# The gather half of a PEER layer: V rows summed by TensorE, token tile by token tile

## The diff under test

U gathers get a ring of 4 slots and V gathers a ring of 8. Units now run token tile by token tile (all 8 heads of tile 0, then of tile 1), fully unrolled. U gathers run two units ahead of V gathers (`LEAD = 2`), and the two are issued alternately. A V slot holds 4 picks of 32 tokens instead of one pick of 128; ScalarE rearranges the expert numbers for it. VectorE writes weight tiles (identity times share), TensorE multiplies them with the V slots and sums a whole token tile over its 8 heads in PSUM, and VectorE merges PSUM into `x1` once a tile.

```diff
-GATHERS = 8
-EARLY = 4
+U_RING = 4
+V_RING = 8
+GROUP = 32
...
+            for u in range(LEAD):
+                pool.wait_ge(unit_ids, u + 1)
+                for k in range(PK):
+                    gather_u(u, k)
...
+            pool.wait_ge(h2_ready, NT)
+            pool.wait_ge(small_full, U_late + 20 + 4 * NT)
+            for u in range(UNITS):
+                if u + LEAD < UNITS:
+                    pool.wait_ge(unit_ids, u + LEAD + 1)
+                pool.wait_ge(v_ids, u + 1)
+                for k in range(PK):
+                    if u + LEAD < UNITS:
+                        gather_u(u + LEAD, k)
+                    gather_v(u, k)
...
+            def spread_ids(u):
+
+                act.wait_ge(unit_ids, u + 1)
+                for g in range(4):
+                    for i in range(4):
+                        ins = act.activation(v_eid[i * GROUP:(i + 1) * GROUP, u, :, g],
+                                             eid[g * GROUP:(g + 1) * GROUP, u, 4 * i:4 * i + 4], ACT.Copy)
+                ins.then_inc(v_ids, 1)
...
-                for k in range(PK):
-                    i = t * UNIT_ROWS + PK + k
-                    slot = landed(i)
-
-                    dve.wait_ge(slot_free, h * (NT * UNIT_ROWS) + i)
-                    dve.scalar_tensor_tensor(x1[:, t, :], slot, share[:, t, k:k + 1],
-                                             x1[:, t, :], ALU.mult, ALU.add).then_inc(slot_free, 1)
+                if u >= 2:
+                    dve.wait_ge(v_free, 4 * (u - 1))
+                for g in range(4):
+                    tokens = slice(g * GROUP, (g + 1) * GROUP)
+                    for i in range(4):
+                        ins = dve.tensor_tensor(
+                            weight[i * GROUP:(i + 1) * GROUP, u % 2, :, g, :],
+                            ident[tokens, tokens].unsqueeze(1).broadcast_to([GROUP, 4, GROUP]),
+                            share[tokens, u, 4 * i:4 * i + 4].unsqueeze(2).broadcast_to([GROUP, 4, GROUP]), ALU.mult)
+                ins.then_inc(weighed, 1)
+
+            def merge(t):
+
+                dve.wait_ge(v_free, 4 * PH * (t + 1))
+                for i, ps in enumerate(((A, B), (small, pair_d))[t]):
+                    cols = x1[:, t, i * 2 * BANK:(i + 1) * 2 * BANK]
+                    dve.tensor_tensor(cols, cols, ps[:, :, :].rearrange("p b n -> p (b n)"),
+                                      ALU.add).then_inc(merged, 1)
...
+            ticked_dots(0, 0, 4)
...
+            top_experts(1, two_dots)
+            ticked_dots(0, 8, 4)
...
+            top_experts(2, two_more)
+            for u in range(1, UNITS):
+                some_dots(u, 0, 4)
+                weights_of(u - 1)
...
+                if u + LEAD < UNITS:
+                    top_experts(u + LEAD, four_dots)
...
+                some_dots(u, 12, 4)
+                if u == PH + LEAD:
+                    merge(0)
+            weights_of(UNITS - 1)
+            merge(1)
...
+            pe.wait_ge(small_free_act, sf_act_l + 4 + 4 * NT)
+            for u in range(UNITS):
+                t, h = u // PH, u % PH
+                pe.wait_ge(weighed, u + 1)
+                for q in range(4):
+                    n = PK * u + 4 * q
+                    for g in range(4):
+                        pe.wait_ge(v_landed[(n + g) % V_RING], ((n + g) // V_RING + 1) * 16)
+                    for c in range(4):
+                        ps = ((A, B), (small, pair_d))[t][c // 2]
+                        for g in range(4):
+                            ins = pe.matmul(ps[g * GROUP:(g + 1) * GROUP, c % 2, :], weight[:, u % 2, q, g, :],
+                                            v_slots[:, (n + g) % V_RING, c * BANK:(c + 1) * BANK],
+                                            start=h == 0 and q == 0, stop=h == PH - 1 and q == 3)
+                    ins.then_inc(v_free, 1)
```

More of the change, by code:

```diff
@@ L229, in hybrid_block @@
     yt_lo = sb("yt_lo", [P, 4, T], F32R)
+    UNITS = NT * PH
     top[0] = r_after_y
@@ L247, in hybrid_block @@
     q_act_lo = sb("q_act_lo", [P, KC, T], F32R)
-    sc_first = sb("sc_first", [P, 2 * (PH + 1), NK])
-    sc_u = sb("sc_u", [P, 2, NK])
+    sc_first = sb("sc_first", [P, 2 * PH, NK])
     top_v = sb("top_v", [P, 2, PK])
@@ L253, in hybrid_block @@
     cand = sb("cand", [P, PK, PK])
-    pair_v = sb("pair_v", [P, PK])
     pair_i = sb("pair_i", [P, PK], U32)
@@ L259, in hybrid_block @@
     part = sb("part", [P, 2, PK])
[L260 to L263, removed]
+    pair_v = sb("pair_v", [P, UNITS, PK])
+    g_max = sb("g_max", [P, UNITS])
+    g_sum = sb("g_sum", [P, UNITS])
     g_inv = sb("g_inv", [P, 1])
[L265 to L268, removed]
+    eid = sb("eid", [P, UNITS, PK], U32)
+    gate = sb("gate", [P, UNITS, PK])
+    dots = sb("dots", [P, UNITS, PK])
+    gelu = sb("gelu", [P, UNITS, PK])
     assert top[0] <= r_after_y
     top[0] = r_late
-    sc = [sc_first, sb("sc_last", [P, 2 * (PH + 1), NK])]
+    sc = [sc_first, sb("sc_last", [P, 2 * PH, NK])]
+    v_eid = sb("v_eid", [P, UNITS, PK // 4, 4], U32)
+    weight = sb("weight", [P, 2, PK // 4, 4, GROUP])
+    share = sb("share", [P, UNITS, PK])
     top[0] = r_act
-    slots = sb("slots", [P, GATHERS, D])
-    assert EARLY * D * 4 <= 2 * KC * T * 4
-    assert top[0] <= r_bc and most[0] <= nc.sbuf_usable_end, most[0]
+    u_slots = sb("u_slots", [P, U_RING, D])
+    v_slots = sb("v_slots", [P, V_RING, D])
+    assert U_RING * D * 4 <= 2 * KC * T * 4
+    assert top[0] <= r_after_bc and most[0] <= nc.sbuf_usable_end, most[0]
     with ExitStack() as ctx:
@@ L346, in hybrid_block @@
         h2_ready = sem("h2_ready")
-        sc_padded = sem("sc_padded")
-        unit_sc = sem("unit_sc")
         unit_ids = sem("unit_ids")
@@ L351, in hybrid_block @@
         gate_exp = sem("gate_exp")
-        gathered = [sem(f"gathered{i}") for i in range(GATHERS)]
-        slot_free = sem("slot_free")
+        u_landed = [sem(f"u_landed{i}") for i in range(U_RING)]
+        v_landed = [sem(f"v_landed{i}") for i in range(V_RING)]
+        u_free = sem("u_free")
+        v_free = sem("v_free")
+        v_ids = sem("v_ids")
         shared = sem("shared")
         gelued = sem("gelued")
+        weighed = sem("weighed")
+        merged = sem("merged")
         stored = sem("stored")
@@ L389, in hybrid_block @@
         SCORES_AT = 0
-        UNIT_ROWS = 2 * PK
-        def slot_of(i, early):
-            return i % EARLY if early else (i + EARLY) % GATHERS
+        LEAD = 2
         def gate_loads(trips, k):
@@ L507, in _ @@
                         full_block(d * (2 * KP) + (base + k * KP), k * KP, w, d * (2 * BANK) + k * BANK)
-            sp.wait_ge(slot_free, PH * NT * UNIT_ROWS)
             for t in range(NT):
+                sp.wait_ge(merged, 2 * (t + 1))
                 sp.dma_start(out[0, t * P:(t + 1) * P, :], x1[:, t, :]).then_inc(stored, 16)
@@ new lines, in gather_u, with gather_v @@
+            def gather_u(u, k):
+                n = PK * u + k
+                if n >= U_RING:
+                    pool.wait_ge(u_free, n - U_RING + 1)
+                    pool.sem_inc(pool_passed, 1)
+                pool.indirect_dma_start(u_slots[:, n % U_RING, :], None, peer_u[0],
+                                        bass.IndirectOffsetOnAxis(ap=eid[:, u, k:k + 1], axis=0)
+                                        ).then_inc(u_landed[n % U_RING], 16)
+            def gather_v(u, m):
+                n = PK * u + m
+                if n >= V_RING:
+                    pool.wait_ge(v_free, (n - V_RING) // 4 + 1)
+                    pool.sem_inc(pool_passed, 1)
+                pool.indirect_dma_start(v_slots[:, n % V_RING, :], None, peer_v[0],
+                                        bass.IndirectOffsetOnAxis(ap=v_eid[:, u, m // 4, m % 4:m % 4 + 1], axis=0)
+                                        ).then_inc(v_landed[n % V_RING], 16)
@@ L629, in _ @@
             pool.wait_ge(w_used, n_pq)
-            for t in range(NT):
-                gather(0, t, True)
+            for u in range(LEAD):
+                pool.wait_ge(unit_ids, u + 1)
+                for k in range(PK):
+                    gather_u(u, k)
             pool.wait_ge(w_used, n_all)
-            with pool.Fori(1, PH) as h:
-                for t in range(NT):
-                    gather(h, t, False)
+            pool.wait_ge(h2_ready, NT)
+            pool.wait_ge(small_full, U_late + 20 + 4 * NT)
@@ L893, in _, with unit_softmax @@
                     x1_turn(2 * (b - 1) + X1_AT.index(k))
[L894 to L903, removed]
+            def unit_softmax(u):
+                act.wait_ge(top_ready, u + 1)
+                act.activation(gate[:, u, :], pair_v[:, u, :], ACT.Exp, bias=g_max[:, u:u + 1],
+                               accum_out=g_sum[:, u:u + 1]).then_inc(gate_exp, 1)
+            def spread_ids(u):
[5 more added lines that the diff above has]
+                ins.then_inc(v_ids, 1)
             def query_scores(b):
@@ L920, in _ @@
```

(94 more changed lines are left out.)

## What the kernel has to compute

```python
s1, i1 = lax.top_k(sc[..., 0, :], 16)
s2, i2 = lax.top_k(sc[..., 1, :], 16)
top_s, pos = lax.top_k(cand_s, 16)            # 16 of the 256 sums
eid = jnp.take_along_axis(cand_i, pos, axis=-1)
gate = jax.nn.softmax(top_s, axis=-1)
act = gelu(einsum('bthkd,btd->bthk', peer_u[eid], h))
x = x + einsum('bthk,bthkd->btd', gate * act, peer_v[eid])
```

## Baseline

| what | value |
|---|---|
| median of 3 runs | 2766.89 us (2762.41 to 2767.75) |
| profiled execution: span | 2763.9 us |
| profiled execution: VectorE busy | 2181.4 us, 79% |
| TensorE busy | 1378.2 us, 50% |
| GpSimd busy | 1095.1 us, 40% |
| gather queue (q0) | 541.10 MB, 48.8% of 16 engines' span |

### Its profile

How to read it: one execution, slowest core, us unless ns; L and a number is a source line. 1 busy time by engine, 2 the same in 40 slices (tenths; PEclk the granted TensorE clock), 3 DMA queues, 4 the chain that set the end, 5 groups by cost and what they waited for, 6 DMA issues and landing times.

```text
span 2763.9 us, 26883 instructions
## 1 busy us (share of the span) xinstructions
PE 1378.2 (50%) x8087; PEld 1221.7 (44%) x8087; DVE 2181.4 (79%) x2799; ACT 756.9 (27%) x1081; POOL 1095.1 (40%) x622
## 2 busy tenths in 40 slices
PE   7899999999999999999860000000000000000000
PEld 6799888988988988978860000000000000000000
DVE  5888546566566566575789899999999999999998
ACT  4456455545545545545430000000000000000000
POOL 1000011001001001040137876777777777777774
PEclk9799999999999999999985555555555555555555
DMA  5244555555555555565689999999999999999998
GB/s 181 77 152 152 167 168 166 148 172 167 148 171 167 149 169 167 151 211 189 234 327 371 377 421 400 391 409 403 379 402 391 396 403 400 389 389 398 401 403 319
DMA packets 209723, 765.40 MB, mean 277 GB/s; under 512 B 18776, under 2 KB 53904, under 8 KB 143248
## 3 DMA queue, kind: packets, MB, share of 16 engines
q0 software_dynamic: 74432, 541.10, 48.8%
q1 hardware_dynamic: 134832, 223.61, 26.0%
q10 hardware_dynamic: 416, 0.16, 0.0%
HBM read 762.70 MB, written 2.10 MB: 277 GB/s over the span
## 4 chain that ended last, share of the span: by engine, by line
PE 45%; DVE 42%; issue 8%; DMA 2%; POOL 2%; ACT 1%; DVEq 0%; ACTq 0%; POOLq 0%; SPq 0%
DVE x L1395 18%; DVE slots L1373 16%; PE accA L1462 5%; PE accA L1463 5%; PE accA L1464 5%; PE accB L1462 4%; PE accB L1464 4%; PE accB L1463 4%; PE accB L1454 3%; PE accB L1456 3%; PE accB L1455 3%; PE small L1472 1%; POOL slots L624 1%; PE pair_d L1454 1%; PE pair_d L1456 1%
## 5 line engine op out<-in xcount | busy, mean ns | idle before, releaser
L965 DVE TENSOR_TENSOR w_lo<-w_raw,w_hi 128x1024 fp32r<-128x1024 f32 (+1 forms) x420 | 521.2, 1251 | 348.5 <-ACT w_hi L648 346.9
L1395 DVE SCALAR_TENSOR_TENSOR x<-slots,share,x 128x2048 f32<-128x2048 f32 x256 | 602.1, 2352 | 21.7 <-DMA slots<-in_peer_v_dram,eid 9.9
L624 POOL DMA_INDIRECT slots<-in_peer_v_dram,eid x256 | 524.2, 2048 | 212.0 <-DVE dots L1373 130.2
L624 POOL DMA_INDIRECT slots<-in_peer_u_dram,eid x256 | 466.6, 1823 | 298.2 <-PE accB L1456 116.2
L1373 DVE CUSTOM_DVE_ANT_0 slots<-slots,h 128x2048 f32<-128x2048 f32 x256 | 572.6, 2287 | 13.5 <-DMA slots<-in_peer_u_dram,eid 9.1
L648 ACT ACTIVATE w_hi<-w_raw 128x1024 fp32r<-128x1024 f32 (+1 forms) x420 | 441.1, 1057 | 411.1 <-PE accB L1464 139.7
L946 ACT ACTIVATE gelu<-dots 128x16 f32<-128x16 f32 x16 | 3.5, 216 | 1230.7 <-DVE dots L1373 1230.7
L580 POOL TENSOR_TENSOR y_skip<-x_tok,per_head_g 128x512 f32<-128x512 f32 x16 | 24.2, 1535 | 473.5 <-ACT x_tok L855 473.5
L1462 PE MATMUL accA<-w_hi,act_hi 128*128 128x512 f32 x352 | 143.8, 409 | 6.8 <-DVE act_lo L1011 3.6
L1454 PE MATMUL accB<-act_hi,w_hi 128*128 128x256 f32 x512 | 145.0, 283 | 1.3 <-ACT ya L814 1.3
L1456 PE MATMUL accB<-act_hi,w_lo 128*128 128x256 f32 x512 | 144.8, 283 | 0.0
(11 more groups left out here) (356 smaller groups left out, 3515.0 us busy)
## 6 DMA issues: line engine op xcount, KB each, us to landing
w_raw<-in_w_in_dram SPq DMA_DIRECT2D x168, 512.0 KB, 3.5
w_raw<-in_w_in_dram SPq DMA_DIRECT2D x128, 256.0 KB, 3.5
w_raw<-in_w_o_ssm_dram SPq DMA_DIRECT2D x64, 512.0 KB, 3.8
w_raw<-in_w_o_attn_dram SPq DMA_DIRECT2D x32, 512.0 KB, 4.0
w_raw<-in_w_out_dram SPq DMA_DIRECT2D x32, 512.0 KB, 4.2
w_raw<-in_w_peer_q_dram SPq DMA_DIRECT2D x32, 512.0 KB, 4.1
w_raw<-in_w_uq_dram SPq DMA_DIRECT2D x8, 512.0 KB, 5.5
w_raw<-in_w_ukv_dram SPq DMA_DIRECT2D x8, 512.0 KB
```

What stands on the lines that cost most here:

```text
L624: pool.indirect_dma_start(slots[:, slot, :], None, table, bass.IndirectOffsetOnAxis(ap=eid[:, t, k:k + 1], axis=0)).then_inc(gathered[slot ...
L965: dve.tensor_tensor(w_lo[:, slot, :, 0:w], w_raw[:, slot, :, 0:w], w_hi[:, slot, :, 0:w].bitcast(F32), ALU.subtract).then_inc(lo_split, 1)
L1395: dve.scalar_tensor_tensor(x1[:, t, :], slot, share[:, t, k:k + 1], x1[:, t, :], ALU.mult, ALU.add).then_inc(slot_free, 1)
```

## Forecast, written ahead of the run

The prediction took the DMA queue, no longer VectorE, to bound the gather phase: 1480 us until V gathers start, 1224 us for 480 gathers and 20 us of tail give 2724; it predicted 2725 us, range 2688 to 2788.

## On the chip

New time over old: 0.9851, so faster.

The changed kernel takes 2723.6 us (2721.7 to 2728.21, 4 runs) against 2766.73 us (4 runs, the three of the table above and one more), a ratio of 0.9851 with a 95% interval of 0.9837 to 0.9864. The forecast was 2725 us. The profiled execution has a span of 2720.0 us.

The account below looks back on a forecast made before the run.

Parts of the forecast that it names:

- The limit behind VectorE: Gather phase: with VectorE relieved the DMA queue bounds, carrying up to 420 GB/s, 2.50 us a gather against 2.65.
- The rival: Gather phase: DMA share 0.99 already is the queue's limit, 2.65 us a gather, ending near 2775 us; chance of slower 0.24.
- VectorE's new load: Gather phase: VectorE needs about 52 us a unit (16 dots, 9 us top-k, 5 us weights) instead of 85 us.
- The time of one gather: Gather phase: the 480 gathers left take about 2.55 us each, 1224 us, as V slots freed by fours leave small gaps.
- The start: Start of gather phase: V gathers begin near 1480 us, about where the old kernel has also consumed 33 gathers.
- The end: Tail behind the gathers: last matmuls, merge and one store add some 20 us.
- The sum: Whole kernel: start of V gathers, 480 gathers and tail, 1480 + 1224 + 20 = 2724 us.
- TensorE: Gather phase: 64 matmuls of 512 columns take 55 us a unit without overlap, 109 us at half clock.

## Looking back

### Why the prediction was right, and which of its steps were not

The main cause of the gain is that the sum of the V rows left VectorE, which had set the pace of the gathers; from then on the gather queue sets it, at 419 to 420 GB/s instead of 396 to 398. Between 1600 and 2600 us this alone is worth 21 MB, 50 us; the kernel took 2723.6 us instead of 2766.7. It was tested from the other side: the kernel before with only half of its V sum, and nothing else changed, ran its steady part at 420 GB/s too and took 2690.7 us. So neither the further slots nor the alternating order nor the layout with 4 picks of 32 tokens is needed for the 420 GB/s. And with half of each dot product left out, the changed kernel stayed at 420 GB/s: faster slot turnover on VectorE gives nothing more in the steady part. GpSimd's issues also became shorter (1.9 to 2.0 us before, 1.2 us after), but they did not set the pace before: had they, VectorE would have stood waiting for landed rows, and over the whole run it waited 19 us for them.

**The limit behind VectorE.** The prediction took 420 GB/s, the top of the sawtooth in the trace before, as what the queue can carry, against a mean of 395. That held to the percent. The rival, that a DMA share of 0.99 meant a full queue, fell: the share went from 0.99 to 1.01 while the bytes rose by 6%. The time from issue to landing moved more: 8.6 us for V and 10.2 us for U before, 17.8 and 16.8 us after. It is no sure sign either, as V rows still landed after 11.1 us in the kernel with half of the V sum, whose queue was full (U rows after 16.8 us). The Trainium skill, on the page DMA: Bandwidth & Descriptors, section Where 436 GB/s comes from, puts the ceiling of the ports into SBUF at 435 GB/s; the 420 measured here lie 3% under it. The same section has the HBM side as binding, at about 358 GB/s for each of the two cores that share a stack. One core runs here, every steady row is above 358, and the measurement decides.

**VectorE's new load.** 52 us a unit (16 gathers of U and 16 of V) was the forecast. From 1700 to 2000 us VectorE is busy 182.2 of 300 us at 80 us a unit, so 49 us; the sixteen weight multiplies take 282 ns each, 4.5 us a unit against an estimate of 5.

**The time of one gather.** This step failed: 2.55 us a gather was forecast for the whole phase, put down to gaps because slots come free by fours. In the steady part there are next to no gaps, and 420 GB/s is 2.50 us a gather. Such gaps do exist when there is no second set of slots: with 4 V slots a round of eight gathers took 28 us instead of 20 and the kernel 3240.5 us.

**The start.** This step failed too. V gathers were to start near 1480 us with as many gathers behind them as before. The first V gather was issued at 1490.5 us, and by 1480 us GpSimd had issued 30 gathers, all of U, where the kernel before had issued 36. VectorE's work paces those two units, and the queue has gaps: 276 GB/s from 1400 to 1500 us instead of 340. From 1350 to 1500 us that is 6.3 MB, 15 us. The widest gap lies between 1411.4 and 1430.7 us, in which GpSimd issues nothing; from 1420 to 1430 us the DMA engines move 7 GB/s. All four U slots are full, no V gather may start yet, and in its program order VectorE splits the last weight pieces and begins a top-k between the dot that ends at 1409.4 us and the next one at 1427.6 us. With half of each dot product left out the hole stays (22 us without an issue), but the start is 12 us faster and the kernel took 2710.6 us. With the U gathers led by one unit instead of two the kernel took 2711.6 us, with a full queue from 1450 us on.

**The end.** 20 us were set for the last matmuls, the merge and the store. From the last wait of TensorE for a gather (2707.1 us) to the end are 12.9 us, but ahead of it lie two units of V gathers alone, in which GpSimd waits 50 us in all for TensorE to free four slots at a time. Together the stretch behind 2600 us loses 20 us against 420 GB/s.

**The sum.** 1480 + 1224 + 20 gave 2724, with 480 gathers behind 1480 us. In the changed kernel the gather queue moved 507 MB from 1480 to 2707 us, which is 484 gathers in 1227 us, 2.54 us each. The forecast of 2.55 was therefore right as a mean for a wrong reason. Against 2.50 us each the prediction set 26 us of gaps and 20 us of tail, 46 us. Measured are 10 us for four more gathers left, 19 us lost on the way (about 10 of them behind 2600 us, in the end with V gathers alone) and 13 us of tail, 42 us. The misses cancel, and that the forecast came within 2 us of the measured 2723.6 is to that extent luck.

**TensorE.** 55 us a unit at full clock, 109 at half, was reckoned for 64 matmuls that do not overlap. Measured are 5.8 us a group of four slots (16 matmuls), 23 us a unit, at a granted clock of 0.62 to 0.64, since four neighbours that write different 32 output partitions run at the same time. With the inner loops swapped only two do, a group takes 11.6 us, and the kernel took 2748.0 us; the 24 us are lost in the end with V gathers alone. The Trainium skill's page TensorE: Matmul & The Clock Gate, section Part 3: Packing small matmuls — row/col tiling, tells of this for outputs 32 wide on different output partitions, with 2.38 times the rate for three; the trace agrees in kind, and shows that four ran at once where they were neighbours in the program and only two where the four matmuls of one group of partitions followed each other.

### What to carry to other kernels

When one engine is busy 97% and a queue shows a share of 0.99, look at the rate slice by slice and at the time to landing. A rate that swings (351 to 423 GB/s here), and landings well short of what all slots would give (9 to 10 us here, where 8 slots of 2.6 us are 21), point to the engine as the pacer, and to the top of the swing as the next limit. The rate is the surer sign of the two. Moving work off the pacing engine is worth only the distance to that limit, here 6% of the rate, and the old kernel with half of that work left out, nothing moved, reached the same limit. A ring that is freed in groups needed a second group of slots here. Issuing one stream two units ahead of the other left the queue short at the start and the other stream alone at the end; one unit ahead was 12 us faster.

### What the runs showed of the hardware

- Gathers of 128 rows of 8 KB ran at a steady 418 to 420 GB/s wherever the queue was kept fed: with 8 or 12 slots, two V layouts, two orders. The packet share of the DMA engines read 0.99 at 396 GB/s and 1.01 at 420, so it did not tell a full queue from a nearly full one.
- GpSimd's time to issue a gather went with VectorE's work. From 1700 us on the mean was 1.9 us for U and 2.0 us for V in the kernel before, 1.4 and 1.5 us there with half of the V sum left out, 1.2 us in the changed kernel, and 0.96 us there with half of each dot product left out. Two issues and the dot beside the first in the changed kernel (start us, duration):

```profile
2570.01 2.29 DVE L1354 CUSTOM_DVE_ANT_0 u_slots<-u_slots,h 128x2048 f32<-128x2048 f32 x1 [1.22 <-DMA u_slots<-in_peer_u_dram,eid]
2570.84 2.27 POOL L624 DMA_INDIRECT v_slots<-in_peer_v_dram,v_eid  x1 [0.30 <-issue]
...
2573.42 0.94 POOL L614 DMA_INDIRECT u_slots<-in_peer_u_dram,eid  x1 [0.30 <-issue]
```

  The issue that began while a dot ran took 2.27 us and ended after it, the one that found VectorE idle 0.94 us. What of VectorE's work holds the issue up was not isolated. It is not its load alone: with the matmul loops swapped VectorE did the same work, and the mean was 1.4 us. The Trainium skill's page SBUF — State Buffer, section Who interferes with whom, has a lock between the two engines for VectorE instructions with two SBUF inputs and GpSimd instructions that read SBUF, and the dot product has two such inputs; but the same section infers that writing DMA descriptors is not held up by such an instruction. So the lock is a candidate and no shown cause.
- TensorE's granted clock was 0.62 to 0.64 of full speed as a mean in a phase where it worked 5.8 us and idled 14 us in turn. In one group of the changed kernel, behind 14.9 us of idle, it was 0.50 (1.2 GHz) from 2117.0 to 2121.5 us and 0.94, nearly all at 2.4 GHz, from 2121.5 to 2123.0 us. The median record is 1061 ns in the first half of a group and 593 ns in the second.
